# Expert layers: the second token tile's up product moves from VectorE to ScalarE and GpSimd

### What is the reference?

```python
for e in range(N_EXPERTS):                                   # 8
    h = jax.nn.silu(t @ w_gate_e[e]) * (t @ w_up_e[e])
    out = out + gates[:, e:e + 1] * (h @ w_down_e[e]).astype(jnp.float32)
```

### Which lines change?

In groups two to six of the first seven experts (35 groups) VectorE forms only the first tile's product. The second tile's up product is copied out of PSUM to `hb` by ScalarE, after two of its four weight units, and GpSimd multiplies it in place by `sg`. TensorE waits for GpSimd before it transposes.

```diff
+        def pool_takes(e, i):
+
+            return e + 1 < NE and 0 < i < GROUPS - 1
...
-                hand(ins[0], b[1], who)
+                hand(ins[0], b[1], "act" if by_pool[0] else who)
                 hand(ins[-1], b[0], who)
                 split_done(for_act if who == "act" else for_dve, 1)
                 point("gate" if who == "act" else "up")
+                if by_pool[0]:
+                    products[0] += 1
+                    point("second up")
 
             def turn_hidden(n, big=None, pool=LOW):
                 eng.wait_ge(dve_freed.sem, pe.point("up", dve_freed))
+                if by_pool[0]:
+                    eng.wait_ge(second_product.sem, products[0])
                 b = [fill(pool), fill(pool)]
...
                 for i in range(GROUPS):
+                    by_pool[0] = False
                     gate_or_up(HALF, "act", big, after_unit=(lambda: turn_first(HALF, big)) if i == 1 else None)
+                    by_pool[0] = pool_takes(e, i)
                     gate_or_up(HALF, "dve", big)
...
                         if i + 1 < GROUPS:
-                            expert_high(4 if i else 2)
+                            expert_high(2)
+                            if pool_takes(e, i):
+                                b = take()
+                                A(hb[:, 1, :], b[:, :], ACT.Copy).then_inc(act_freed.sem, act_freed.tick())
+                            expert_high(2 if i else 0)
                             hidden_high(HALF, False)
...
-            def hidden_product(n, normed=True):
+            def hidden_product(n, normed=True, tiles=(1, 0)):
                 eng.wait_ge(act_freed.sem, dve.point("gate", act_freed))
-                for tt in (1, 0):
+                for tt in tiles:
                     b = take()
...
                         weights_low(3 if 0 < i < GROUPS - 1 else 2)
-                        hidden_product(HALF)
+                        hidden_product(HALF, tiles=(0,) if pool_takes(e, i) else (1, 0))
                         weights_low(1)
...
+            for e in range(NE - 1):
+                for i in range(GROUPS):
+                    if pool_takes(e, i):
+                        eng.wait_ge(act_freed.sem, pool.point("second up", act_freed))
+                        nc.gpsimd.tensor_tensor(hb[:, 1, :], hb[:, 1, :], sg[:, 1, :],
+                                                ALU.mult).then_inc(second_product.sem, second_product.tick())
```

More of the change, by code:

```diff
@@ L306, in build @@
         dve_freed = signal("dve_emptied")
+        second_product = signal("second_tile_product")
         high_act = signal("weights_high")
@@ L465, in _ @@
             hidden_at = [0]
+            by_pool = [False]
+            products = [0]
             inputs_at = [0]
```

### Where does the old version spend its time?

One profiled execution on the slowest core, in us unless ns is written; L12 is line 12 of the kernel. 1 busy time (PEld: TensorE's weight loads), 2 busy tenths in 40 slices (PEclk: granted clock), 3 DMA queues, 4 the chain that ended last, 5 costly groups with the idle time before them and its releaser, 6 DMA issues.

```text
span 2477.9 us, 30459 instructions
## 1 busy us (share of the span) xinstructions
PE 2451.2 (99%) x12032; PEld 2042.5 (82%) x12032; DVE 1851.6 (75%) x1862; ACT 1553.5 (63%) x1896; POOL 35.3 (1%) x36
## 2 busy tenths in 40 slices
PE   8999999999999999999999999999999999999998
PEld 8788888897887889978888897888888888888886
DVE  6877744478675546645554478999999999999998
ACT  5675543457465444365443447788778787878886
POOL 1000000000000000010000001000000000000001
PEclk9999999999999999999999999999999999999999
DMA  7444655454345564675654556999999999999996
GB/s 251 152 136 153 221 182 171 135 174 159 104 162 208 205 212 154 198 261 178 227 179 174 177 190 268 404 363 406 369 398 374 402 377 385 391 383 396 377 389 254
DMA packets 183223, 637.96 MB, mean 257 GB/s; under 512 B 11196, under 2 KB 52594, under 8 KB 139914
## 3 DMA queue, kind: packets, MB, share of 16 engines
q1 hardware_dynamic: 179562, 622.87, 68.1%
q0 software_dynamic: 3488, 12.59, 1.3%
HBM read 616.54 MB, written 18.88 MB: 256 GB/s over the span
## 4 chain that ended last, share of the span: by engine, by line
PE 93%; DVE 3%; ACT 2%; DMA 1%; issue 1%; SPq 0%; DVEq 0%; ACTq 0%
PE bank L561 89%; PE bank L598 2%; DVE split L2150 2%; PE bank L905 2%; DMA ring<-in_moe_w_gate 1%; ACT split L1536 1%; ACT parts L1536 0%; PE bank L1457 0%; DVE parts L2130 0%; DVE parts L2219 0%; DVE oT_high L2164 0%; ACT L1536 0%; DMA const<-in_tables 0%; DVE x_resid L2192 0%; DVE tmp L2207 0%
## 5 line engine op out<-in xcount | busy, mean ns | idle before, releaser
L561 PE MATMUL bank<-split,parts 128*128 128x512 f32 (+1 forms) x6432 | 1467.7, 388 | 7.1 <-DVE split L2150 2.2
L561 PEld LDWEIGHTS bank<-split,parts 128*128 128x128 f32 x6432 | 1186.3, 188 | 255.1 <-issue 16.0
L1536 ACT ACTIVATE split<-ring 128x2048 fp32r<-128x2048 f32 x444 | 848.6, 1922 | 442.7 <-PE bank L561 405.4
L2150 DVE TENSOR_TENSOR split<-ring,split 128x2048 fp32r<-128x2048 f32 x444 | 994.3, 2283 | 59.1 <-ACT split L1536 58.8
L2219 DVE TENSOR_TENSOR parts<-bank,parts 128x512 fp32r<-128x512 f32 x128 | 82.4, 686 | 157.5 <-ACT parts L1536 156.1
L1536 ACT ACTIVATE halves<-ring 128x1024 fp32r<-128x1024 f32 x96 | 101.0, 1061 | 129.9 <-PE bank L561 129.4
L2164 DVE TENSOR_TENSOR halves<-ring,halves 128x1024 fp32r<-128x1024 f32 x96 | 116.2, 1224 | 73.0 <-ACT halves L1536 72.3
L561 PE MATMUL bank<-ring_low,z_high 128*128 128x512 f32 (+2 forms) x384 | 146.8, 382 | 0.0
L561 PE MATMUL bank<-xparts,halves 128*128 128x256 f32 x960 | 116.4, 283 | 0.0
L561 PEld LDWEIGHTS bank<-xparts,halves 128*128 128x128 f32 x960 | 115.5, 192 | 0.5 <-DVE xparts L2130 0.2
L561 PE MATMUL bank<-z_high 128*128 128x512 f32 (+3 forms) x304 | 111.0, 365 | 0.0
(11 more groups left out here) (345 smaller groups left out, 2346.8 us busy)
## 6 DMA issues: line engine op xcount, KB each, us to landing
ring<-in_moe_w_gate SPq DMA_DIRECT2D x112, 1024.0 KB, 8.4
ring<-in_moe_w_up SPq DMA_DIRECT2D x112, 1024.0 KB, 7.9
ring<-in_moe_w_down SPq DMA_DIRECT2D x112, 1024.0 KB, 8.0
ring<-in_w_gate_up SPq DMA_DIRECT2D x44, 1024.0 KB, 5.8
ring<-in_w_in SPq DMA_DIRECT2D x40, 1024.0 KB, 5.3
ring<-in_ret_w_in SPq DMA_DIRECT2D x24, 1024.0 KB, 5.3
ring<-in_w_down SPq DMA_DIRECT2D x22, 1024.0 KB, 7.1
ring<-in_w_in SPq DMA_DIRECT2D x20, 880.0 KB, 4.9
```

The source lines that it names most:

```text
L561: return nc.tensor.matmul(o, l, r, start=first, stop=final, **kw)
L1536: return nc.scalar.activation(out, in_, func, **kw)
L2150: V.tensor_tensor(split[:, split_place(m), 1, :], ring[:, n % RING, :], split[:, split_place(m), 0, :].bitcast(F32), ALU.subtract).then_in ...
```

### What were the times without the change?

| | |
|---|---|
| median of 3 runs | 2477.52 us (2476.56 to 2481.93) |
| the profiled execution | 2479.77 us, span 2477.9 us |
| TensorE busy, whole span | 2451.2 us (99%) |
| VectorE busy, whole span | 1851.6 us (75%) |
| ScalarE busy, whole span | 1553.5 us (63%) |
| GpSimd busy, whole span | 35.3 us (1%) |
| chain of waits: TensorE's line L561 | 89% |
| 2040 to 2160 us (experts): TensorE / VectorE / ScalarE busy | 119.81 / 113.46 / 97.46 us of 120 |
| same stretch: granted TensorE clock, GB/s moved | 1.00, 387 |
| VectorE, one 128x512 product into `tmp` (L2207) | 681 ns |
| ScalarE, one 128x512 copy into `tmp` from a bank | 593 ns |
| VectorE, one 128x2048 low part (L2150) | 2283 ns |
| ScalarE, one 128x2048 high part (L1536) | 1922 ns |

### Faster or slower?

The edit cost 1.6% of the run time.

The changed kernel took 2518.76 us (median of 4 runs, 2516.14 to 2522.18) beside 2477.75 us for the kernel before: ratio 1.0162, 95% interval 1.0150 to 1.0174, so 41 us slower. The prediction was slower, 2494 us, with 2512 as the upper end; the direction held, the size did not.

A forecast was written before the change was run, and what follows sets the result against it. The prediction took TensorE to set the end in the expert stage. It added one loss, 20 groups at 0.83 us or 17 us, to the kernel before's 2478 us, giving 2494 us, range 2477 to 2512.

The forecast's parts named there:

- TensorE is the limit: Expert stage: TensorE runs a group's 72 weight products in 16.62 us without a stop; transposes close the period at 16.8 us.
- VectorE's saving is worth nothing: Expert stage: the 0.68 us product VectorE loses per group buys almost nothing, 0 to 2 us in all.
- the wait ahead of the transposes: TensorE's wait in each group now also hangs on ScalarE's copy and GpSimd's product; transposes delayed 0.83 us when held.
- a hold that the setup of the kernel before already showed: Earlier rows: GpSimd's small product held until VectorE's subtraction ended at 27.67, finishing 0.59 us later; the subtraction took 2.83 us.
- the weight copies of ScalarE are paced by TensorE: Expert stage: ScalarE's weight copies themselves wait for TensorE, so the delay isn't won back; up to 29 us over 35 groups.
- The sum behind the 0.83: Steady group: subtraction ends 1963.72, plus GpSimd's 1.28 us gives 1965.0, 0.83 us after the transposes were due at 1964.17.
- one steady price times an assumed count: Expert stage: 20 groups at 0.83 us each, 17 us slower in all; slower was given 0.73.
- The assumed share of 20: Of 35 groups, 20 taken as held; where VectorE runs late, GpSimd comes first and nothing is lost.

### Why the time was forecast on the right side but too short

**Main cause.** The second tile's product now ends on GpSimd, and there it is held by VectorE. GpSimd asked for its product 0.39 us after VectorE had begun a subtraction with both inputs in SBUF. The product took 3.04 us where it takes 1.3 us unhindered, and TensorE, which sets the end in the expert stage, stood waiting for it ahead of the transposes: 29.7 us in all. What follows from those waits, slower transposes (6.2 us) and a lower clock (9.4 us), less 3.9 us that the kernel before lost in the same groups, brings this to the 41 us. One added wait shows it: with VectorE made to wait for GpSimd before its next subtraction, all but one of the 35 products took 1.27 to 1.32 us and the kernel 2482.6 us, where it took 2518.8.

The Trainium skill states this, in "SBUF — State Buffer", section "Who interferes with whom": the two engines contend only for the port pair that they share, which is an exclusive lock. A VectorE instruction with two SBUF inputs contends there with a GpSimd instruction that reads SBUF, one with at most one SBUF input does not (outside the 2-port modes), and the order of issue decides who blocks. The traces agree on all three points: GpSimd second, 3.04 us; VectorE second, 3.00 us for 2.28; VectorE with one of its inputs in PSUM beside a GpSimd product at work, 0.68 us as always.

**What the prediction had right.** That TensorE is the limit and VectorE's saving is worth nothing: the copy alone, with the second tile's product left out, gave 2480.7 us, a ratio of 1.0006. That the loss would be the wait ahead of the transposes, by a hold that the setup of the kernel before already showed (a 128x256 GpSimd product took 2.79 us beside a VectorE subtraction, 0.74 us later on without one). And that the weight copies of ScalarE are paced by TensorE, so that the loss recurs in each group.

**A size that came near partly by luck.** A steady group was to lose 0.83 us, and its period went from 16.79 to 17.55, 0.76 us more. The sum behind the 0.83 had GpSimd's full 1.28 us follow the subtraction that holds it, where 1.15 did, and nothing for the step from GpSimd's end to TensorE's start, which took 0.37. It had the subtraction end 0.45 us ahead of the moment at which the transposes' weight load was due, and it ended some 0.74 us ahead of it. These errors nearly cancel.

**The step that failed: one steady price times an assumed count.** The prediction's sum was one term, 20 held groups of the 35 at 0.83 us each, 17 us. Even all 35 at that price would have been 29 us. It fell short by 24 us: 4.6 by the count, 14.0 by the third group of each expert and 9.4 by the clock, less the 3.9 that the kernel before had lost there already.

**The count.** 28 groups were late, all but the second of each expert. In the late groups the subtraction starts as soon as ScalarE's weight copy and VectorE's first product are through, and the copy that GpSimd waits for comes next in ScalarE's own order, so the subtraction is first. That order isn't bound to come: with the same product on GpSimd but nobody waiting for it, and TensorE on time, 12 of the 35 began ahead of the subtraction and took 1.30 us. The assumed share of 20 had no row behind it. At 0.77 us (0.55 of waiting and 0.22 of slower transposes) 28 groups make 21.6 us.

**The term that was missing: the third group of each expert.** The prediction priced every group as the steady one. In the third group the weights arrive late; in the trace of before too ScalarE stood 1.93 us for a transfer there. TensorE hardly felt it (the longest wait at its transposes was 0.46 us), as VectorE took both up products directly out of PSUM there. The changed kernel put ScalarE's copy behind two late weight copies, and the whole chain of copy, hold and product behind that: waits of 1.5 to 3.3 us, 17.9 us in seven experts, where 0.55 each would have been 3.9. That is 14 us which the sum did not hold. The hold and the late weights share it, for with the hold taken away by the added wait, six of the seven third groups still waited, 0.70 to 1.55 us.

**A second missing term: the clock.** Behind each of the six waits of 2.3 to 3.3 us TensorE's granted clock was 0.51 to 0.65 on average over the following 3.1 us, down from 1.00, and the group took 1.3 to 1.7 us longer; 9.4 us together. Behind waits of 0.55 and 1.47 us, and behind one of 1.55 in the kernel with the added wait, it stayed at 1.00. This is read from the traces; no run changed the clock by itself.

**ScalarE's place was the cheap way out.** With the copy one weight unit earlier, everything else being as changed, GpSimd was still held (3.01 us) but ended 2.1 us ahead of the transposes, and the kernel took 2476.4 us, ratio 1.0006 to the kernel before. So the work on GpSimd and the mutual hold are harmless as long as they end ahead of TensorE's transposes. It also shows that, with the cost gone, the change has nothing to give.

### What carries over to other kernels?

Before work goes to GpSimd, look at what VectorE does at the moment when GpSimd would start: if it is an instruction with both inputs in SBUF, add its remainder to GpSimd's time and see whether the sum still ends before the reader needs it. Give a handed-over piece the earliest place in the order of the engines ahead of it, since a place that is in time in a steady group is late where a transfer is. And price a chain in its worst recurring group as well as in the usual one: here the third group of an expert cost more than the three behind it together (17.9 us of waiting in all beside 11.8).

### What did the runs show of the hardware that was not expected?

- A hold goes both ways within one encounter: 1.74 us for the GpSimd product (3.04 for 1.30) and 0.72 us for the VectorE subtraction behind it (3.00 for 2.28). With a product of this size on GpSimd that wrote to a tile nobody reads, and nobody waiting for it, both were held as long and the kernel took 2476.3 us, as before.
- The held product ended 1.15 us after the subtraction that held it, less than the 1.30 us it takes alone: a part of it seems to be done before the hold, which no run separates.
- TensorE's granted clock fell behind each of the six stops of 2.32 to 3.28 us (0.54 behind 2.32, 0.51 behind 3.28), though it is busy for 98% of the span. Behind those of 1.47 and 1.55 us it stayed at 1.00. The Trainium skill, in "TensorE: Matmul & The Clock Gate", section "What's actually happening", says that a clock gate sets the rate by how busy TensorE has been recently, with the lower rate being the default. The trace agrees with the first, by the 0.51 behind 3.28 us without work; the default no run here shows.
